# Loading two more chunks of the second pass into expert-row slots, with six slots for the first 24 rows

## The chip, the cores and the metric

One core of a Trainium2 chip. The metric is the time of one execution on the device, in microseconds (us). All data is 32-bit floating point.

## What is computed

A two-layer decoder trunk for 256 prompt tokens and 32 sample tokens of width 1024. Layer 0 mixes tokens with a gated MLP (`z = gelu(x @ w_in)`, split into u and v, v normalised and mixed over positions, `(u * mixed) @ w_out`), layer 1 with a short convolution. Each is followed by an expert mixer, which is where most of the bytes go:

```python
q = (xb @ w_query).reshape(PEER_BLOCK, PEER_HEADS, 2, D_HALF)
s = jnp.einsum('thpd,hpkd->thpk', q, sub_keys)
sv, si = lax.top_k(s, TOPK_HALF)
cand = sv[:, :, 0, :, None] + sv[:, :, 1, None, :]
cv, ci = lax.top_k(cand..., TOPK)
idx = i1 * N_KEYS + i2
g = jax.nn.softmax(cv, axis=-1)
a = jax.nn.gelu(jnp.einsum('thkd,td->thk', expert_u[idx], xb))
out = jnp.einsum('thk,thkd->td', g * a, expert_v[idx])
```

Each token picks 16 experts of 16384 for each of 8 heads, and needs the u vector and the v vector (1024 numbers each) of every one.

## The kernel before, in words

**Tiles, items, turns.** Tokens lie in three tiles: 0 and 1 with 128 prompt tokens each, 2 with the 32 sample tokens. An *item* or *expert row* is one gather by GpSimd (line 679): for each of 128 partitions the u and v vector of one chosen expert, 2 x 1024 numbers, 1 MiB in all, into a slot of `uvring`, which has 8 slots. There are 576: 128 for tile 0 of layer 0, then 128 for tile 1, 32 for tile 2 (the tokens' heads folded over the partitions), and the same in layer 1. For row n, VectorE multiplies the u half with the tokens and sums (`dot`, line 1392), ScalarE applies gelu, the gate and makes a diagonal matrix (lines 1016, 1024, 1028), and TensorE multiplies the diagonal with the v half into an accumulator (`weigh`, line 726, 8 matmuls). The last of them increments `v_tensor`, which frees the slot. A planner at import (`plan_steps`) hands out all other work of VectorE, ScalarE and TensorE (the dense layers, the routing) to turns: in turn p an engine does item p's work and then its planned steps; on TensorE the planned steps come first. Each engine takes its list in order.

**Passes and chunks.** The weights are read as chunks of 1 MiB, `w_chunks[c]`, a matrix block of 1024 rows by 256 columns. Pass 0 (layer 0, tile 0) uses chunks 0 to 31: 0 to 7 for v, 8 to 15 for u, 16 to 23 for the output projection, 24 to 31 for the queries. Pass 1 (layer 0, tiles 1 and 2) uses the same matrices as chunks 32 to 63, pass 2 and 3 do layer 1. Pass 0 comes ahead of the items; the later passes are spread over the turns of the items before them. Five chunks of a layer stay in `kept` for both its passes (in layer 0 chunks 1, 5, 12, 30, 31, so 33, 37, 44, 62, 63 aren't loaded). SP, in one queue and in the order of the numbers, issues the loads (line 624) and waits before each for the last use of the place it goes to. `plan_homes` gives the places. The `wring` of two holds chunks 34 and 35, then 36 and 38, then 39 and 40, and so on; chunk 32 goes to the arena. In pass 0, while no expert rows are there, slots of `uvring` hold weight chunks as well: slots 2 to 7 the early ones (chunk 22 is last in slot 2, chunk 23 in slot 3), and slots 0, 1, 4, 5, 6, 7 the query chunks 24 to 29.

**The start of the stream.** GpSimd issues row n into slot n % 8. The first eight wait for the slot's last chunk; the later ones for `v_tensor` of row n-8. Rows 0, 1 to 7, and 8 to 15 wait also for their indices, which VectorE's routing of the first head gives in three portions. Meanwhile TensorE finishes the queries of pass 0 (query blocks 2k and 2k+1 use chunk 24+k), and from turn 11 on does, for chunk c of pass 1, the v block of tile 1 (line 769, 16 matmuls at 128x256) and the quarter matmuls of tile 2 (`vq`, line 745, 16 small matmuls): c = 4, that is chunk 36, stands in turn 20, and c = 6, chunk 38, in turn 25. In turn p `weigh(p)` comes behind them. Between a quarter matmul group and the next v block lie two or three weighings.

The slot of a row is written three times in the kernel: in GpSimd's loop, in TensorE's `weigh` (line 711) and in VectorE's `dot` (line 1390).

Of the kernel before, what the change touches and what calls it, by code (L numbers as in the profile page):

```python
# [28 lines left out]
HEADS, NKEYS, TOPK = 8, 128, 16  # L29
# [21 lines left out]
PASS_CHUNK0 = [sum(len(LAYER_CHUNKS[l]) for l, _ in PASSES[:n]) for n in range(len(PASSES) + 1)]  # L51
# [8 lines left out]
RING = 8  # L60
DIAGS = 8
TILE_ITEMS = [HEADS * TOPK, HEADS * TOPK, FHEADS * TOPK]
ITEMS = [(l, t, i) for l in range(LAYERS) for t in range(NT) for i in range(TILE_ITEMS[t])]
ITEM0 = {(l, t): ITEMS.index((l, t, 0)) for l in range(LAYERS) for t in range(NT)}
LAST = {lt: n + TILE_ITEMS[lt[1]] - 1 for lt, n in ITEM0.items()}


def plan_homes():

    places = [("slot", s) for s in (5, 6, 7, 2, 3, 4)] + [("ring", r) for r in range(WRING)]
    queries = [("slot", s) for s in (0, 1, 4, 5, 6, 7)]
    home, uses, counts = [], {}, {"early": 0, "query": 0, "ring": 0}

    def take(what, of):
        counts[what] += 1
        return of[(counts[what] - 1) % len(of)]

    for n in range(PASS_CHUNK0[-1]):  # L80
        c = n - max(p for p in PASS_CHUNK0 if p <= n)
        kept = KEPT[0 if n < PASS_CHUNK0[2] else 1]
        if c in kept:
            at = ("kept", kept.index(c))
        elif n == PASS_CHUNK0[1]:
            at = ("arena", 0)
        elif n < 24:
            at = take("early", places)
        elif n < PASS_CHUNK0[1]:
            at = take("query", queries)  # L90
        else:
            at = take("ring", [("ring", r) for r in range(WRING)])
        home.append(at)
        uses.setdefault(at, []).append(n)
    first = [n for n in range(24) if home[n][0] != "kept"][len(places)]
    return home, uses, first


HOME, USES, PREFETCHED = plan_homes()


def scores_of(l, t):
# [350 lines left out]
def trunk(nc, x_tok, w_chunks, rows, ln_gain, ln_bias, w_s, b_s, conv_w, conv_state, sub_keys,  # L453
          expert_uv, ident_c, iota_c, fold_c, tril_c, smask_c,
          y_tok, v_rows, conv_prompt, conv_sample):
    with ExitStack() as ctx:
        def sb(name, shape, dt=F32):
            return ctx.enter_context(nc.sbuf_tensor(name, shape, dt))

        def sem(name):  # L460
            return ctx.enter_context(nc.semaphore(name))
# [6 lines left out]
        uvring = sb("uvring", [P, RING, 2 * D])  # L468
# [96 lines left out]
        uv_landed = [sem(f"uv_landed{r}") for r in range(RING)]  # L565
# [3 lines left out]
        v_tensor, acc_read = sem("v_tensor"), sem("acc_read")  # L569
# [8 lines left out]
        def wait_group(e, key):  # L578
            e.wait_ge(group_done, G[key][0])
# [16 lines left out]
        def wait_unused(e, n):  # L596

            kind, what = CHUNK_AFTER[n]
            if kind == "part":
                e.wait_ge(part_used, what)  # L600
            else:
                wait_group(e, what)
# [60 lines left out]
        @block.gpsimd  # L663
        def _(pool):
            for n, (l, t, i) in enumerate(ITEMS):
                if n < TOPK:

                    if n < 2:
                        pool.wait_ge(hastened, n + 1)
                    elif n == 8:  # L670
                        pool.wait_ge(routed, 1)
                elif i % TOPK == 0 and (l, t, i // TOPK) in ROUTES:
                    pool.wait_ge(routed, ROUTES.index((l, t, i // TOPK)) + 1)
                if ("slot", n) in USES:
                    wait_unused(pool, USES["slot", n][-1])
                if n >= RING:

                    pool.wait_ge(v_tensor, n - RING + 1)
                pool.indirect_dma_start(  # L679
                    uvring[:, n % RING, :], None, expert_uv,  # L680
                    bass.IndirectOffsetOnAxis(ap=idx[t][:, i:i + 1], axis=0),
                ).then_inc(uv_landed[n % RING], 16)

        @block.tensor
        def _(pe):
# [22 lines left out]
            def weigh(n):  # L708

                l, t, _ = ITEMS[n]  # L710
                first, last, row = n == ITEM0[l, t], n == LAST[l, t], uvring[:, n % RING, :]
                if first and n:
                    pe.wait_ge(acc_read, list(LAST).index((l, t)))
                pe.wait_ge(diag_ready, n + 1)
                if t == 2:

                    for q in range(4):
                        mm = nc.tensor.matmul(acc[32 * q:32 * q + 32, 0:256], diag[:, n % DIAGS, 0:32],  # L718
                                              row[:, D + 256 * q:D + 256 * (q + 1)], start=first, stop=last)
                else:  # L720


                    for c in range(2):
                        for i in range(2):
                            j = i if c == 0 else 1 - i
                            mm = nc.tensor.matmul(acc[64 * j:64 * j + 64, 512 * i:512 * (i + 1)],  # L726
                                                  diag[64 * i:64 * i + 64, n % DIAGS, :],
                                                  row[64 * i:64 * i + 64, D + 512 * c:D + 512 * (c + 1)],
                                                  start=first, stop=last)
                mm.then_inc(v_tensor, 1)  # L730
# [18 lines left out]
            def do(k):  # L749
                kind = k[0]  # L750
                if kind == "xT":
                    _, l, which, t, j = k
                    wait_norm(pe, which, l, t, j)
                    pe.wait_ge(ident_landed, 16)
# [5 lines left out]
                    mm.then_inc(group_done, 1)  # L760
                elif kind == "v":
                    _, c, t = k
                    n = 0 if t == 0 else 1
                    w = chunk(n, c)
# [7 lines left out]
                elif kind == "vq":  # L772

                    _, c = k
                    w = chunk(1, c)
                    if c == 0:
# [130 lines left out]
            for p in range(-1, TURNS):  # L907


                for k in PLAN["PE"].get(p, []):  # L910
                    do(k)
                for n in (p - 1, p):
                    if 0 <= n < len(ITEMS) and (n in ITEM0.values()) == (n == p - 1):
                        weigh(n)
# [152 lines left out]
        def _(dve):  # L1067
# [319 lines left out]

            def dot(n):
                _, t, i = ITEMS[n]
                slot, c = n % RING, n % (2 * TOPK)  # L1390
                dve.wait_ge(uv_landed[slot], 16 * (n // RING + 1))
                nc.vector.scalar_tensor_tensor(  # L1392
                    out=uvring[:, slot, 0:D], in0=uvring[:, slot, 0:D], scalar=1.0, in1=xn[t][:, :],
                    op0=ALU.mult, op1=ALU.mult, accum_out=a_raw[:, c:c + 1]).then_inc(dotted, 1)
# [28 lines left out]
            for p in range(TURNS):  # L1423

                if p in ITEM0.values():
                    l, t, _ = ITEMS[p]
                    wait_norm(dve, "ffn", l, t)
                    if t == 2:
                        dve.wait_ge(xn2_spread, (FOLD - 1) * (l + 1))
                if p < len(ITEMS):  # L1430
                    dot(p)
                for lt, end in LAST.items():
                    if p == end + 2 and lt != (1, 2):
                        add_sum(*lt)
                for k in PLAN["DVE"].get(p, []):
                    do(k)
# [55 lines left out]
```

## Time and profile before

| | |
|---|---|
| median of 3 runs | 1762.87 us (1762.39 to 1763.18) |
| the profiled execution | 1762.12 us |
| its span, first to last instruction | 1760.3 us |
| mean granted TensorE clock | 0.816 of full speed |
| moved by DMA | 720.99 MB, of it 604.02 by the gathers |
| busy: TensorE, VectorE, ScalarE, GpSimd | 76%, 61%, 37%, 35% of the span |

The profile is of one execution. Its page cuts the span in 40 equal slices of 44 us. In the groups by line, "idle before" is the time that the engine stood idle just before the instructions of the group, with what ended most of it. In the timeline each row is an instruction or several alike in a run, with its start, its duration, and in brackets the idle time before it and what ended that. All times count from the start of the span.

### The profile page before, as it was taken

The numbers are of one execution on the slowest core, as the hardware profiler recorded it, in microseconds if no ns is written. First come the engines' busy times: TensorE is split into PE (matmuls) and PEld (weight loads), VectorE is DVE, ScalarE is ACT, GpSimd is POOL, SyncE is SP. The second block draws the span as 40 slices with busy tenths as digits, with TensorE's granted clock in tenths as the row PEclk, the third lists the DMA queues.
The fourth block names the chain that finished last, engine by engine and source line by source line (L and its number), as shares of the span: only waits on it lengthen the run. The fifth ranks groups of instructions, "written<-read, shape, count | busy, mean of one in ns | idle before, by whom it ended". The sixth has DMA issues, their size and how long they took to land.

```text
span 1760.3 us, 23612 instructions
## 1 busy us (share of the span) xinstructions
PE 1332.2 (76%) x8384; PEld 646.9 (37%) x8384; DVE 1082.5 (61%) x2638; ACT 653.7 (37%) x2126; POOL 622.1 (35%) x580
## 2 busy tenths in 40 slices
PE   8999998898868767887654598787795666676643
PEld 7985555554534433451110265244441111111100
DVE  1358668555656555556676756677567766666454
ACT  1115444234334323333444533326343434333343
POOL 0014334334334332333444343334343434434341
PEclk9999999999978998886655699898986766667755
DMA  9979999999999999999999999999999999999996
GB/s 375 405 278 397 403 420 421 421 420 422 420 421 421 421 420 421 419 420 421 419 413 421 405 422 421 421 421 421 421 409 418 418 421 421 421 421 412 422 410 280
DMA packets 101335, 720.99 MB, mean 410 GB/s; under 512 B 12129, under 2 KB 12897, under 8 KB 14017
## 3 DMA queue, kind: packets, MB, share of 16 engines
q0 software_dynamic: 82944, 604.02, 83.0%
q1 hardware_dynamic: 17760, 114.81, 15.9%
q8 instruction: 66, 1.08, 0.3%
q10 hardware_dynamic: 512, 0.66, 0.2%
q14 instruction: 53, 0.43, 0.1%
HBM read 717.93 MB, written 1.52 MB: 409 GB/s over the span
## 4 chain that ended last, share of the span: by engine, by line
DMA 53%; PE 31%; DVE 6%; ACT 5%; issue 3%; POOL 1%; DVEq 0%; ACTq 0%; POOLq 0%
DMA uvring<-expert_uv_dram,idx 51%; PE psum L726 11%; PE psum L737 9%; DVE uvring L1392 4%; PE psum L873 4%; PE psum L769 3%; DMA wring<-w_chunks_dram 2%; POOL uvring L679 1%; ACT diag L1028 1%; ACT wgt L1024 1%; PE psum L894 1%; ACT a_gelu L1016 1%; PE psum L745 1%; PE psum L759 1%; PE psum L808 1%
## 5 line engine op out<-in xcount | busy, mean ns | idle before, releaser
L1392 DVE SCALAR_TENSOR_TENSOR uvring<-uvring,xn 128x1024 f32<-128x1024 f32 x576 | 704.8, 1225 | 542.6 <-DMA uvring<-expert_uv_dram,idx 536.2
L679 POOL DMA_INDIRECT uvring<-expert_uv_dram,idx x576 | 621.9, 1080 | 1114.4 <-PE psum L726 861.3
L726 PE MATMUL psum<-uvring,diag 64*64 64x512 f32 x4096 | 680.1, 757 | 307.8 <-ACT diag L1028 285.6
L1016 ACT ACTIVATE a_gelu<-a_raw 128x1 f32<-128x1 f32 x576 | 116.4, 202 | 870.3 <-DVE uvring L1392 869.8
L726 PEld LDWEIGHTS psum<-uvring,diag 64*64 64x64 f32 x4096 | 130.3, 153 | 731.2 <-ACT diag L1028 635.1
L737 PEld LDWEIGHTS psum<-xT,wring 128*128 128x128 f32 x1440 | 196.0, 199 | 68.2 <-issue 60.9
L737 PE MATMUL psum<-xT,wring 128*128 128x160 f32 (+1 forms) x1440 | 214.1, 304 | 3.0 <-DMA wring<-w_chunks_dram 3.0
L1028 ACT ACTIVATE diag<-twin,wgt 128x64 f32<-128x64 f32 x512 | 178.1, 348 | 48.6 <-ACT wgt L1024 2.2
L1024 ACT ACTIVATE wgt<-a_gelu,gate 128x1 f32<-128x1 f32 x576 | 169.7, 295 | 20.9
L718 PE MATMUL psum<-uvring,diag 128*32 128x256 f32 x512 | 67.1, 629 | 93.6 <-ACT diag L1028 83.8
L737 PEld LDWEIGHTS psum<-xT,kept 128*128 128x128 f32 x512 | 69.6, 201 | 22.2 <-issue 21.4
L923 ACT ACTIVATE arena<-psum 128x160 f32<-128x160 f32 (+2 forms) x160 | 45.8, 286 | 83.0 <-PE psum L737 44.0
L737 PE MATMUL psum<-xT,kept 128*128 128x128 f32 (+1 forms) x512 | 75.8, 305 | 0.0
L873 PE MATMUL psum<-wring,arena 128*128 128x256 f32 x288 | 70.8, 402 | 3.5 <-DMA wring<-w_chunks_dram 3.3
L718 PEld LDWEIGHTS psum<-uvring,diag 128*32 128x32 f32 x512 | 13.3, 141 | 149.0 <-ACT diag L1028 134.9
L873 PEld LDWEIGHTS psum<-wring,arena 128*128 128x128 f32 x288 | 56.4, 200 | 25.4 <-issue 11.3
L1392 DVE DVE_READ_ACCUMULATOR uvring<-uvring,xn 128x1 f32 x576 | 47.4, 82 | 0.0
L737 PE MATMUL psum<-xT,uvring 128*128 128x128 f32 x352 | 42.8, 282 | 0.7 <-ACT xT L941 0.7
L737 PEld LDWEIGHTS psum<-xT,uvring 128*128 128x128 f32 x352 | 41.8, 198 | 0.9 <-ACT xT L941 0.9
L808 PE MATMUL psum<-x,ident 64*128 64x512 f32 x56 | 33.2, 697 | 10.3 <-DMA x<-rows_dram 5.3
L1125 DVE FIND_INDEX8 ti<-tv,scores 128x8 uint32<-128x128 f32 x144 | 38.4, 284 | 0.3 <-issue 0.3
L1016 ACT ACT_TABLE_LOAD x29 | 37.2, 1283 | 0.5
(142 smaller groups left out, 846.3 us busy)
## 6 DMA issues: line engine op xcount, KB each, us to landing
wring<-w_chunks_dram SPq DMA_DIRECT2D x68, 1024.0 KB, 9.5
uvring<-w_chunks_dram SPq DMA_DIRECT2D x23, 1024.0 KB, 12.3
kept<-w_chunks_dram SPq DMA_DIRECT2D x10, 1024.0 KB, 13.6
uvring<-expert_uv_dram,idx POOLq DMA_INDIRECT x576, 16.2
x<-x_tok_dram SPq DMA_DIRECT2D x2, 512.0 KB, 5.0
uvring<-ln_gain_dram SPq DMA_DIRECT2D x1, 1024.0 KB, 27.7
uvring<-ln_bias_dram SPq DMA_DIRECT2D x1, 1024.0 KB, 28.3
keys<-sub_keys_dram SPq DMA_DIRECT2D x2, 512.0 KB, 18.5
```

The lines of the kernel that those rows point to most:

```text
L679: pool.indirect_dma_start(uvring[:, n % RING, :], None, expert_uv, bass.IndirectOffsetOnAxis(ap=idx[t][:, i:i + 1], axis=0),).then_inc(uv_ ...
L718: mm = nc.tensor.matmul(acc[32 * q:32 * q + 32, 0:256], diag[:, n % DIAGS, 0:32], row[:, D + 256 * q:D + 256 * (q + 1)], start=first, stop ...
L726: mm = nc.tensor.matmul(acc[64 * j:64 * j + 64, 512 * i:512 * (i + 1)], diag[64 * i:64 * i + 64, n % DIAGS, :], row[64 * i:64 * i + 64, D ...
L737: mm = nc.tensor.matmul(bank(key, WIDTH[n]), w[:, k, j * P:(j + 1) * P], act[:, k, 0:cols], start=(k == 0), stop=(k == KD - 1))
L769: mm = nc.tensor.matmul(bank(k, WCOLS, ROWS[t]), xT[:, kk, LCOL[t]:LCOL[t] + ROWS[t]], w[:, kk, :], start=(kk == 0), stop=(kk == KD - 1))
L808: nc.tensor.matmul(bank(k), matrix, values, start=True, stop=True).then_inc(group_done, 1)
L873: mm = nc.tensor.matmul(bank(key, WCOLS, ROWS[t]), act[:, h * KD + kk, LCOL[t]:LCOL[t] + ROWS[t]], w[:, kk, :], start=(h == 0 and kk == 0) ...
L923: nc.scalar.activation(out, bank(key, n, rows), func).then_inc(scalar_read, 1)
L1016: nc.scalar.activation(a_gelu[:, c:c + 1], a_raw[:, c:c + 1], ACT.Gelu_apprx_tanh).then_inc(gelu_done, 1)
L1024: nc.scalar.mul(wgt[:, c:c + 1], a_gelu[:, c:c + 1], gate[t][:, i:i + 1]).then_inc(weighed, 1)
L1028: nc.scalar.mul(diag[:, n % DIAGS, 0:32 if t == 2 else 64], fold[:, :] if t == 2 else twin[:, :], wgt[:, c:c + 1]).then_inc(diag_ready, 1)
L1392: nc.vector.scalar_tensor_tensor(out=uvring[:, slot, 0:D], in0=uvring[:, slot, 0:D], scalar=1.0, in1=xn[t][:, :], op0=ALU.mult, op1=ALU.mu ...
```

## The change

Chunks 36 and 38, the fifth and seventh of the second pass, no longer go to the weight ring but to slots 2 and 3 of `uvring`. The first 24 expert rows go round the other six slots, 0, 1, 4, 5, 6, 7. From row 24 on all eight are used, in the order 2, 0, 1, 4, 5, 6, 7, 3 for n % 8 from 0 to 7. `ROW_HAD[n]` is the row that was in the slot before, or None, in which case GpSimd waits for the last chunk in it; `NTH[n]` counts the rows of the slot. So row 24 is the first in slot 2 and waits for chunk 36 to be used, row 31 the first in slot 3 and waits for chunk 38. The other chunks of the second pass keep their place in the ring, each pair one step earlier: 39 and 40 follow 34 and 35.

```diff
@@ plan_homes
         elif n == PASS_CHUNK0[1]:
             at = ("arena", 0)
+        elif n in (PASS_CHUNK0[1] + 4, PASS_CHUNK0[1] + 6):
+            at = ("slot", 2 + (n == PASS_CHUNK0[1] + 6))
         elif n < 24:
@@
+def plan_slots():
+    six, eight = (0, 1, 4, 5, 6, 7), (2, 0, 1, 4, 5, 6, 7, 3)
+    slots = [six[n % 6] if n < 24 else eight[n % 8] for n in range(len(ITEMS))]
+    had, nth, last, count = [], [], {}, {}
+    for n, slot in enumerate(slots):
+        had.append(last.get(slot))
+        last[slot] = n
+        count[slot] = count.get(slot, 0) + 1
+        nth.append(count[slot])
+    return slots, had, nth
+
+SLOT, ROW_HAD, NTH = plan_slots()
@@ GpSimd
-                if ("slot", n) in USES:
-                    wait_unused(pool, USES["slot", n][-1])
-                if n >= RING:
-                    pool.wait_ge(v_tensor, n - RING + 1)
+                if ROW_HAD[n] is None:
+                    wait_unused(pool, USES["slot", SLOT[n]][-1])
+                else:
+                    pool.wait_ge(v_tensor, ROW_HAD[n] + 1)
                 pool.indirect_dma_start(
-                    uvring[:, n % RING, :], None, expert_uv,
+                    uvring[:, SLOT[n], :], None, expert_uv,
...
-                ).then_inc(uv_landed[n % RING], 16)
+                ).then_inc(uv_landed[SLOT[n]], 16)
@@ TensorE, weigh
-                first, last, row = n == ITEM0[l, t], n == LAST[l, t], uvring[:, n % RING, :]
+                first, last, row = n == ITEM0[l, t], n == LAST[l, t], uvring[:, SLOT[n], :]
@@ VectorE, dot
-                slot, c = n % RING, n % (2 * TOPK)
-                dve.wait_ge(uv_landed[slot], 16 * (n // RING + 1))
+                slot, c = SLOT[n], n % (2 * TOPK)
+                dve.wait_ge(uv_landed[slot], 16 * NTH[n])
```

## Rows read from the trace of the kernel before

**Rows 1.** The page: rate in its 40 slices, two groups by line.

```profile
GB/s 375 405 278 397 403 420 421 421 420 422 420 421 421 421 420 421 419 420 421 419 413 421 405 422 421 421 421 421 421 409 418 418 421 421 421 421 412 422 410 280
...
L1392 DVE SCALAR_TENSOR_TENSOR uvring<-uvring,xn 128x1024 f32<-128x1024 f32 x576 | 704.8, 1225 | 542.6 <-DMA uvring<-expert_uv_dram,idx 536.2
L679 POOL DMA_INDIRECT uvring<-expert_uv_dram,idx x576 | 621.9, 1080 | 1114.4 <-PE psum L726 861.3
```

**Rows 2.** Windows: stretch, length; PE, PEld, DVE, ACT, POOL busy (instructions); clock; DMA share, GB/s.

```profile
112.50:117.50 5.00, 4.59 (x40) 4.30 (x38) 2.61 (x16) 0.93 (x3) 0.88 (x1) 1.00 0.01 5
117.50:125.00 7.50, 7.09 (x64) 7.05 (x64) 6.33 (x27) 2.13 (x6) 2.07 (x3) 1.00 0.53 158
125.00:155.00 30.00, 28.84 (x232) 21.10 (x230) 23.10 (x66) 15.85 (x47) 14.16 (x12) 1.00 0.97 381
155.00:170.00 15.00, 12.25 (x84) 6.70 (x84) 14.40 (x54) 5.93 (x22) 5.61 (x5) 0.89 1.01 423
170.00:185.00 15.00, 15.00 (x110) 8.22 (x106) 13.45 (x32) 5.86 (x21) 6.42 (x6) 1.00 0.95 349
185.00:196.40 11.40, 11.40 (x81) 7.26 (x80) 7.11 (x19) 7.50 (x21) 5.02 (x4) 1.00 1.01 426
196.40:221.00 24.60, 24.60 (x180) 13.07 (x180) 13.94 (x44) 9.67 (x32) 8.50 (x8) 1.00 1.01 420
221.00:258.00 37.00, 35.44 (x228) 19.69 (x220) 25.04 (x55) 17.02 (x48) 15.50 (x14) 1.00 1.01 421
```

**Rows 3.** Timeline: SP's loads of chunks 34/35, 36, 38, 40; VectorE behind the projection.

```profile
98.01 0.98 SPq L624 DMA_DIRECT2D wring<-w_chunks_dram  x2
...
181.67 0.33 SPq L624 DMA_DIRECT2D wring<-w_chunks_dram  x1
...
190.03 0.33 SPq L624 DMA_DIRECT2D wring<-w_chunks_dram  x1
...
211.45 0.33 SPq L624 DMA_DIRECT2D wring<-w_chunks_dram  x1
...
102.90 0.42 DVE L1356 TENSOR_TENSOR x<-x,psum 128x256 f32<-128x256 f32 x1 [6.02 <-PE psum L873]
```

**Rows 4.** Timeline of GpSimd: the gathers of rows 4, 6 to 9, 24 and 27.

```profile
126.60 0.94 POOL L679 DMA_INDIRECT uvring<-expert_uv_dram,idx  x1 [0.30 <-issue]
...
131.20 0.94 POOL L679 DMA_INDIRECT uvring<-expert_uv_dram,idx  x1 [2.31 <-PE psum L737]
134.77 0.93 POOL L679 DMA_INDIRECT uvring<-expert_uv_dram,idx  x1 [2.64 <-PE psum L737]
141.44 1.35 POOL L679 DMA_INDIRECT uvring<-expert_uv_dram,idx  x1 [5.74 <-PE psum L726]
143.09 1.76 POOL L679 DMA_INDIRECT uvring<-expert_uv_dram,idx  x1 [0.30 <-issue]
...
184.68 1.94 POOL L679 DMA_INDIRECT uvring<-expert_uv_dram,idx  x1 [0.30 <-PE psum L726]
...
192.53 1.53 POOL L679 DMA_INDIRECT uvring<-expert_uv_dram,idx  x1 [0.30 <-issue]
```

**Rows 5.** Line 679, issue to landing: row 8; rows 0 to 35; row 27.

```profile
DMA to landing us min/median/max: 6.1/6.1/6.1
...
DMA to landing us min/median/max: 5.4/10.8/16.6
...
DMA to landing us min/median/max: 14.3/14.3/14.3
```

**Rows 6.** Timeline of VectorE: the first normalisation of pass 1.

```profile
151.47 1.39 DVE L1251 SCALAR_TENSOR_TENSOR xn<-x,rstd,psum 128x512 f32<-128x512 f32 x2 [4.92 <-PE psum L808]
```

**Rows 7.** Timeline of TensorE: first v block; quarter matmuls of chunks 36 and 38.

```profile
162.14 5.41 PE L769 MATMUL psum<-arena,xT 128*128 128x256 f32 x16
...
195.43 1.07 PE L745 MATMUL psum<-wring,xT 128*32 128x256 f32 x16
...
210.32 1.07 PE L745 MATMUL psum<-wring,xT 128*32 128x256 f32 x16
```

## The prediction

> **What bounds the kernel now.** I read the page's slices first: from the sixth on, nearly every slice moves about 420 GB/s, and only the first five and the last fall far behind [rows 1]. The groups by line agree: VectorE's dot products wait 536 us in all for gathered expert rows, and GpSimd waits 861 us for a slot that TensorE has yet to free [rows 1]. So the long middle of the kernel is paced by bytes, and a chunk or a row (1 MiB, 1.049 MB each) costs 1.049 MB / 421 GB/s = 2.49 us of it. I call that a unit. A unit moved into time in which the DMA would stand still is worth 2.49 us; time in which it stands still and did not before costs itself.
>
> Then the early stretch by windows [rows 2]. The reader should see a hole: from 112.5 to 117.5 us 5 GB/s, and 158 GB/s up to 125. It comes about because the SP queue, after the ring loads of chunks 34 and 35 at 98 us, waits for chunk 34 to be used, which is the second pass's business, and issues nothing until 181.67 [rows 3]; and because GpSimd by then has at most the indices of row 0. The other thing to see is TensorE: 15.00 of 15 us busy from 170 to 185, 11.40 of 11.4 and 24.60 of 24.6 up to 221. From the first v block at 162 to 221 TensorE sets the pace, the DMA is just behind it (349 GB/s in 170 to 185), and only then are both full [rows 2].
>
> **Part by part.** (1) *Chunks 36 and 38.* Slots 2 and 3 last held chunks 22 and 23, used by the last output-projection matmuls; VectorE adds their result at 102.90 [rows 3]. SP reaches them right behind chunks 34 and 35 (0.98 us of issues from 98.01), so both go out by 103, nothing is queued behind them that mattered, and the loads ahead of them have drained at 112.5, where the rate falls to 5 GB/s. They fill 112.5 to 117.5. Row 0 of the gathers, issued 116.62, isn't delayed: its own data start later than 117.5 (below). Worth 2 x 2.49 = 5.0 us. What each later load gains: chunks 39 and 40 inherit the ring places that 36 and 38 had, so 39 goes out at 181.67 in place of 36, and 40 at 190.03 in place of 38 and not at 211.45 [rows 3]; from chunk 41 on (it waits for chunk 39's use in either kernel) everything is as before. TensorE waits for none of these chunks before 221, so earlier weights save it nothing. Nor is there an extra instruction: as many loads, gathers and matmuls as before.
>
> (2) *Rows 4 to 7.* They lose slots that were free. Row 4 now waits for chunk 28's query blocks (slot 6) and row 5 for chunk 29's (slot 7). Those frees are the 131.20 and 134.77 at which rows 6 and 7 go out now, so rows 4 and 5 slip to these times (row 4 from 126.60), and row 3, which gets chunk 27's slot, by 1 us or so. Rows 6 and 7 slip to the release of rows 0 and 1, the 141.44 and 143.09 of today's rows 8 and 9 [rows 4]. Rows 4 and 5 still land in time: a gather on an idle queue takes 5.4 (the least) to 6.1 us (row 8) [rows 5], so row 5 is there at 140.5. Row 6 lands at 147.5, row 7 between 150 and 151.5. Cover: VectorE has a gap from 146.6 to 151.47, where it waits 4.92 us for TensorE's gain row before it can normalise [rows 6]. Row 7's dot product (1.2 us, plus 0.4 for the reciprocals behind it) must end before that: it ends between 151.7 and 153.1. So VectorE, which is full from 155 to 170 (14.40 of 15 us [rows 2]), and behind it TensorE's first v block, now at 162.14 [rows 7], come 0.2 to 1.7 us late. I take 1.0.
>
> (3) *Rows 8 to 23 on six slots.* Each is now issued when TensorE has weighed row n-6, not n-8. TensorE weighs two or three rows, then spends 4.8 us on v blocks. So the issue of row n moves by two weighings, some 6 us, and its landing by up to as much, yet it stays ahead of its own weighing: a row issued at the weighing of row n-6 has until the weighing of row n, at least 12 us, and needs 5.4 at least and 10.8 at the median of rows 0 to 35 [rows 5]. I book nothing on TensorE for it; without that cover a late row would cost its lateness.
>
> (4) *Row 24.* GpSimd takes its queue in order, and row 24 goes to slot 2, which holds chunk 36 until that chunk's quarter matmuls, 195.43 + 1.07 us, are through [rows 7]. Now row 24 goes out at 184.68 and rows 25 to 27 by 192.53 [rows 4]; all four are held back to 196.4 + 0.4 (issue) + 1.0 (slide of 2) = 197.8 and after. Row 31 likewise waits for chunk 38's use, 210.32 + 1.07 [rows 7]; of the seven rows 24 to 30 that are out by then over two are still to be moved, so that wait is covered.
>
> **The sum, as a ledger of units.** From 112.5 to 196.4 us the windows give 0.03 + 1.19 + 11.43 + 6.35 + 5.24 + 4.86 = 29.1 MB, that is 27.7 units, and to 221 us another 10.3 MB or 9.9 units: 37.6 [rows 2]. Changed: everything that may be issued before row 24 is rows 0 to 23 and chunks 36, 38, 39, 40, 28 units, and it is through at about 198. The next data is row 24's. A row alone lands 5.4 to 6.1 us after its issue, of which 2.49 is transfer; so the data start 3.3 us after the issue, at 201.1. From there to 221 are 19.9 us, 8.0 units: 36.0 in all. The shortfall is 1.6 units, **3.9 us**. In other words the 5.0 us are won, and 8.9 us of new standstill (131 to 147 for want of rows, and 198 to 201 for want of a permitted one) are paid. By 221 both versions have issued the same rows and chunks, and since the DMA is full then (421 GB/s from 221 to 258 [rows 2], and about that in nearly all slices after), nothing gives the 3.9 us back.
>
> The profiled execution took 1762.12 us (span 1760.3), the median is 1762.87, 0.75 above. 1762.12 + 3.9 = 1766.0, beside the median 1766.8.
>
> The restart of an idle queue is the term on which a page bears. The rows show 3.3 us beyond the transfer. The Trainium skill, "DMA: Bandwidth & Descriptors", section "Anatomy of one DMA — SWDGE (gpsimd) path", puts the fixed part of such a DMA at about 2.0 us; by it, as an estimate, the sum would be 2.6 us. The traces' 5.4 to 6.1 us for 1.049 MB stand against that here, and the sum goes by them.
>
> Bounds: a slide of 0.2 to 1.7 us gives 3.1 to 4.6; a restart of 2.9 (row of 5.4 us) to 3.6 (6.1) gives 0.4 less or 0.3 more; a slack that a later stretch has after all, or a row that TensorE must wait for, 1 to 2 us either way. The forecast case runs from +2 to +6.5.
>
> **Rivals.** *A: the win stands (faster).* The 5.0 us of the hole are kept, because the DMA isn't what binds up to 221: TensorE's pace is, and the rows come in time. It decides if the DMA, at 221, has no more backlog than it has now. For it: TensorE without idle time [rows 2]. Against: by the ledger the same issue times leave 1.6 units more to move, and the DMA is full from 185 on. Time 1762.9 - 5.0 = 1757.9. The Trainium skill, same page, "Rules for kernel authors", says to issue a DMA early and wait late so that its fixed cost overlaps; by that rule, this is the outcome. The trace agrees so far that there is idle DMA time ahead for the two loads [rows 2]. Chance 0.13.
>
> *B: it evens out.* The slide is near 0.2, since row 7 lands by 150, and the DMA, whose slices further on fall to 405 and 409 GB/s here and there [rows 1], catches up 1 to 3 us in such stretches. Between 0 and +3: 1764. Against: what TensorE waits for there are rows, which come later too. Chance 0.25.
>
> *C: TensorE starves (much slower).* Rows 24 to 27 go out as a burst behind chunk 40. Row 27, issued 201.6, with the 14.3 us that today's row 27 takes [rows 5], is there at 215.9; the dot product (1.2 [rows 1]), weight and diagonal (an estimated 1.1) take 2.3 more: 218.2, against 213 at which TensorE, with the slide of 1.0, wants it (it is weighed third behind the matmuls that end at 211.4 [rows 7]). TensorE, full until the weights' next stage, would lose 5 on top of the slide: +6, and with the longest landing of rows 0 to 35, 16.6 us [rows 5], +8.3: 1769 to 1771. It decides once row 27 takes over 10 us to land. Against it: behind a queue just run dry the burst drains in order, row 27 by 212. Chance 0.12.
>
> *D: the loads don't come early,* because SP stands at an earlier wait. Then only the six slots count, worse than the forecast; but SP passed chunks 34 and 35 at 98.7 and the next waits are met by 102.9. Some +9 (3.9 and the 5.0 not won), chance 0.01.
>
> **Numbers.** About 0.2% (3.5 us) is what a measurement of this kernel tells from none. The forecast case has 0.49; three quarters of it lie above +3.5. Slower 0.50 (0.37 of the forecast case, 0.12 of C, 0.01 of D), same 0.37 (0.12 of the forecast case, 0.25 of B), faster 0.13 (A). The range reaches down through B to 1761 and up to C's 1771; it leaves out A.
>
> **What would show it.** Right: windows at 112.5 to 117.5 near 421 GB/s; loads at about 99 and 103; rows 6 and 7 issued at 141.4 and 143; the first v block at 163; a GpSimd wait of about 8 us before row 24, released by the quarter matmuls at about 197.4, and the DMA rate dipping for 2 to 3 us behind 198; landings from row 36 on some 4 us later than now. Wrong: landings of row 40 as now or earlier (A, B); TensorE idle on diagonals between 205 and 221 (C). The forecast fails first where it books nothing on TensorE, or if a row on an idle queue starts sooner than 3.3 us.

## The result, and the profile after

The changed kernel takes 1764.89 us (median of 20 runs) against 1762.75 us (20 runs): ratio 1.0014, 95% interval 1.0007 to 1.0020, +2.1 to +2.5 us. That is within the 0.2% that the prediction calls no difference, on its slow side. The forecast of 1766.8 us was 1.9 us too high; its range held the time.

The profiled execution of the changed kernel took 1765.20 us, its span is 1763.4 us, 3.1 more than before. Lines 679, 726, 737, 745, 769 and 1392 of before are now 698, 745, 756, 764, 788 and 1411.

The page's rates answer to [rows 1]. The third slice, with the hole, has 332 GB/s for 278; the fourth and fifth have 348 and 382 for 397 and 403. What was won in one slice (54) was lost in the next two, and a little more (70).

```profile
GB/s 373 404 332 348 382 420 421 421 421 421 420 421 421 421 421 421 421 417 422 418 414 421 398 422 421 421 421 419 421 407 418 416 421 421 421 421 413 422 408 280
```

The windows of the changed kernel, with the columns and stretches of [rows 2]:

```profile
112.50:117.50 5.00, 4.26 (x36) 4.09 (x36) 3.02 (x19) 1.20 (x4) 1.07 (x1) 1.00 0.90 375
117.50:125.00 7.50, 7.43 (x66) 7.46 (x67) 6.27 (x25) 2.26 (x5) 1.87 (x2) 1.00 0.55 177
125.00:155.00 30.00, 28.50 (x232) 20.76 (x232) 23.14 (x66) 15.54 (x47) 11.43 (x11) 1.00 0.88 325
155.00:170.00 15.00, 12.29 (x84) 6.37 (x84) 13.83 (x51) 5.77 (x20) 5.03 (x5) 0.89 1.01 423
170.00:185.00 15.00, 15.00 (x110) 8.22 (x106) 11.14 (x31) 6.21 (x21) 5.90 (x6) 1.00 0.93 324
185.00:196.40 11.40, 11.40 (x85) 7.38 (x88) 6.58 (x12) 7.07 (x19) 1.66 (x2) 1.00 0.99 412
196.40:221.00 24.60, 24.60 (x180) 12.95 (x180) 14.60 (x48) 9.65 (x32) 12.69 (x13) 1.00 0.97 389
221.00:258.00 37.00, 35.30 (x228) 19.68 (x220) 25.11 (x55) 16.45 (x46) 15.47 (x14) 1.00 1.01 420
```

Multiplied out against [rows 2], the balance of data moved since 112.5 us, changed kernel less kernel before, runs: +1.85 MB at 117.5 us, +0.3 at 155, -0.1 at 185, -0.2 at 196.4, -1.0 at 221, and -1.0 at 258. The last two say that the gap stays, because the two are at 421 and 420 GB/s from there on. 1.0 MB are 2.4 us at 421 GB/s, near the measured difference. From other windows of the two traces the gap is 2.4 to 2.6 us at every mark from 258 to 680 us and 3.6 us at 1440; most of that step comes from 1000 to 1040 us, where the layers change.

The two early loads, and the gathers of rows 4 to 7 and 24, in the timelines of SP and GpSimd (the counterpart of [rows 3, 4]):

```profile
99.05 3.78 SPq L643 DMA_DIRECT2D uvring<-w_chunks_dram  x2
...
130.79 0.94 POOL L698 DMA_INDIRECT uvring<-expert_uv_dram,idx  x1 [4.18 <-PE psum L756]
134.36 0.94 POOL L698 DMA_INDIRECT uvring<-expert_uv_dram,idx  x1 [2.64 <-PE psum L756]
140.53 0.94 POOL L698 DMA_INDIRECT uvring<-expert_uv_dram,idx  x1 [5.23 <-PE psum L745]
141.77 1.44 POOL L698 DMA_INDIRECT uvring<-expert_uv_dram,idx  x1 [0.30 <-issue]
...
196.66 0.94 POOL L698 DMA_INDIRECT uvring<-expert_uv_dram,idx  x1 [9.70 <-PE psum L764]
```

Row 24 is held 9.70 us by the quarter matmuls of chunk 36 (line 764), with rows 25 to 27 behind it. Its mark in the windows is the one stretch from 196.4 to 200 us, the kernel before first, then the changed one. Two short windows of the changed kernel show when the rate is back:

```profile
196.40:200.00 3.60, 3.60 (x30) 0.96 (x26) 1.55 (x8) 1.08 (x4) 1.87 (x2) 1.00 1.02 426
...
196.40:200.00 3.60, 3.60 (x27) 0.85 (x27) 1.31 (x3) 0.19 (x2) 2.74 (x3) 1.00 0.74 237
...
199.00:199.50 0.50, 0.50 (x6) 0.14 (x2) 0.50 (x1) 0.00 (x0) 0.36 (x1) 1.00 0.49 180
199.50:200.00 0.50, 0.50 (x3) 0.01 (x1) 0.50 (x3) 0.04 (x1) 0.50 (x1) 1.00 0.97 410
```

TensorE's side, beside [rows 7]:

```profile
162.38 5.02 PE L788 MATMUL psum<-arena,xT 128*128 128x256 f32 x16
...
195.28 1.07 PE L764 MATMUL psum<-uvring,xT 128*32 128x256 f32 x16
```

The first v block starts 0.2 us later than before and is shorter, and chunk 36's quarter matmuls come 0.15 us earlier than before. The whole stream runs a little ahead in this trace: row 0 was issued at 116.21 us, in the kernel before at 116.62. TensorE never lacks a row between 162 and 221 us.

### The profile page after: what moved, and what is told of

The parts are those of the page before. It is cut to its first block, busy times and chain, and to the rows that moved or that the text cites. A ratio compares the mean times of both kernels' runs of the same rounds, so it can differ in the third digit from the quotient of the medians.

```text
span 1763.4 us, 23612 instructions
## 1 busy us (share of the span) xinstructions
PE 1334.3 (76%) x8384; PEld 641.2 (36%) x8384; DVE 1083.3 (61%) x2638; ACT 653.8 (37%) x2126; POOL 618.6 (35%) x580
## 4 chain that ended last, share of the span: by engine, by line
DMA 54%; PE 28%; DVE 7%; ACT 6%; issue 3%; POOL 1%; DVEq 0%; ACTq 0%; POOLq 0%
DMA uvring<-expert_uv_dram,idx 53%; PE psum L745 10%; PE psum L756 9%; DVE uvring L1411 5%; PE psum L892 3%; PE psum L788 3%; POOL uvring L698 1%; ACT diag L1047 1%; ACT wgt L1043 1%; ACT a_gelu L1035 1%; ACT L1035 1%; PE psum L764 1%; PE psum L875 1%; PE psum L778 1%; DMA wring<-w_chunks_dram 1%
## 5 line engine op out<-in xcount | busy, mean ns | idle before, releaser
L745 PE MATMUL psum<-uvring,diag 64*64 64x512 f32 x4096 | 688.7, 764 | 310.5 <-ACT diag L1047 284.0
```

## The experiments

Every difference below is the ratio to runs of the kernel before on the same chip, less 1, times 1762.9 us. Beside it stands what the profile of the run had moved from 112.5 to 221 us, as one window (the "rate"); (363 - rate) x 108.5 / 421 turns it into us against the kernel before. Of the kernel before there is one trace, and the runs come from several chips; how far such a figure can be off is seen below at the run made twice.

**The changed kernel again.**

> The changed kernel again, beside the same runs of the kernel before as the three others. Ledger theory: the DMA engines are the bound from 196 us on, so what counts is the data moved by 221 us; the windows of its profile up to 221 us hold 0.97 MB less than before, 2.3 us, so +2.3 (ratio 1.0013). Rival P (TensorE's pace alone counts until 258 us): +0.2, the slide of the first v block.

Measured 1.0013 (1.0004 to 1.0022), +2.3 us. Rate 355: +2.1. TensorE's pace alone (the rival's +0.2) does not explain it.

**Six slots alone.** The function that gives the slots is kept, the two chunks go back to the ring:

```diff
-        elif n in (PASS_CHUNK0[1] + 4, PASS_CHUNK0[1] + 6):
-            at = ("slot", 2 + (n == PASS_CHUNK0[1] + 6))
```

> Only the six slots for rows 0 to 23; the chunks go as before, so rows 24 and 31 find slots 2 and 3 free. Ledger: in the changed profile 24.16 MB were moved from 112.5 to 185 us, of them 2.10 MB the two chunks in the hole; 22.06 MB are left against 24.22 before, so 2.16 MB or 5.1 us are missing at 185 and stay missing: +4.5 to +5.5. Rival P: 0, as the rows still come before TensorE weighs them. Rival W (the whole cost is row 24's wait for chunk 36): 0.

Measured 1.0033 (1.0021 to 1.0045), +5.8 us. Rate 342: +5.4. Both rivals, which had 0, are out: the six slots cost by themselves, and more than the change as a whole.

**The hole alone.** Eight slots, the loads at 99 and 103 us into slots 2 and 3, their data dropped. The blocks of chunks 36 and 38 compute with another chunk's weights, so part of the output is another:

```diff
+        elif n in (PASS_CHUNK0[1] + 4, PASS_CHUNK0[1] + 6):
+            at = ("kept", 1)
...
+                if n in (PASS_CHUNK0[1] + 4, PASS_CHUNK0[1] + 6):
+                    s = 2 + (n == PASS_CHUNK0[1] + 6)
+                    wait_unused(sp, USES["slot", s][-1])
+                    sp.dma_start(uvring[:, s, :]..., w_chunks[c]).then_inc(slot_landed[s], 16)
+                    return
...
+                if n in (2, 3):
+                    pool.wait_ge(slot_landed[n], 16 * (len(USES["slot", n]) + 1))
```

> Eight slots as before; chunks 36 and 38 are loaded at 99 and 103 us into slots 2 and 3, their data is dropped (rows 2 and 3 wait only for the landing), and v blocks 4 and 6 of pass 1 compute with chunk 5's weights in kept, so that part of the output is another. Chunks 39 and 40 follow 34 and 35 in the ring. Ledger: two units out of the stream into idle time, 2 x 2.49 = -5.0, a little less (-4) where the queue runs dry before 196 us. Rival P: 0. Rival W: -5.0.

Measured 0.9975 (0.9966 to 0.9984), -4.4 us. Rate 384: -5.4. Its trace keeps about 5.5 us up to 680 us and has 3.5 from 1040 on, behind the change of layers; what takes part of the lead there stays open.

**Two loads fewer.** The same without the two loads.

> As the run with the hole filled, but chunks 36 and 38 aren't loaded at all (v blocks 4 and 6 of pass 1 use chunk 5's weights). Ledger: the loads at 99 and 103 us stand in time that was idle, so leaving them out brings nothing more: -4 to -5, within 0.5 us of that run. If loads in the hole delay the loads of the queries or row 0, this one is faster than that one by the delay. Rival P: 0.

Measured 0.9969 (0.9957 to 0.9981), -5.5 us. The intervals of the two runs overlap, so no cost of the loads in the hole can be told from none.

The window from 112.5 to 221 us of the kernel before, the changed kernel, the six slots alone and the hole alone, in four fences:

```profile
112.50:221.00 108.50, 103.76 (x778) 67.70 (x780) 80.93 (x253) 47.87 (x149) 42.65 (x36) 0.98 0.91 363
221.00:400.00 179.00, 163.34 (x1088) 96.30 (x1080) 114.86 (x262) 64.15 (x207) 66.81 (x58) 0.96 1.01 421
```

```profile
112.50:221.00 108.50, 103.48 (x778) 67.23 (x778) 78.60 (x248) 47.72 (x146) 39.64 (x37) 0.98 0.91 354
221.00:400.00 179.00, 163.07 (x1096) 94.23 (x1088) 117.33 (x265) 63.78 (x207) 68.13 (x58) 0.97 1.01 421
```

```profile
112.50:221.00 108.50, 102.13 (x761) 66.80 (x764) 76.06 (x238) 45.13 (x139) 43.23 (x36) 0.98 0.87 342
221.00:400.00 179.00, 163.03 (x1076) 94.15 (x1068) 118.37 (x272) 65.71 (x214) 58.94 (x57) 0.94 1.01 421
```

```profile
112.50:221.00 108.50, 103.47 (x778) 66.94 (x778) 81.51 (x254) 47.64 (x149) 40.72 (x37) 0.98 0.97 384
221.00:400.00 179.00, 167.17 (x1116) 96.68 (x1109) 116.84 (x267) 65.25 (x211) 73.76 (x61) 0.96 1.01 421
```

The reader is to see the last number of each: 363, 354, 342, 384 up to 221 us, and 421 in all four behind it.

**Row 24 unblocked.** The change, but row 26 is the first in slot 2 and row 32 the first in slot 3. The list `order` holds the slots, the oldest first:

```diff
-    slots = [six[n % 6] if n < 24 else eight[n % 8] for n in range(len(ITEMS))]
+    order, slots = [0, 1, 4, 5, 6, 7], []
+    for n in range(len(ITEMS)):
+        if n in {26: 2, 32: 3}:
+            order.insert(0, {26: 2, 32: 3}[n])
+        slots.append(order.pop(0))
+        order.append(slots[-1])
```

> The change, but the six slots go on until row 25; row 26 is the first in slot 2 and row 32 the first in slot 3, so no row stands in GpSimd's queue for chunk 36 or 38 while an older slot is free. Ledger: rows 24 and 25 go out at about 191 and 192 us and not at 196.7, and the rate from 196.4 to 221 us rises from 389 to about 421 GB/s, 0.8 MB or 1.9 us: +0.1 to +1.2 against the kernel before, where the change has +2. Rival C (the wait costs nothing, as TensorE has the rows in time): +2, as the change.

Measured 0.9999 (0.9990 to 1.0008), -0.2 us; rate 360: +0.8. From 185 to 221 us it moves 417 GB/s for the changed kernel's 396 (the second line here):

```profile
185.00:221.00 36.00, 36.00 (x257) 19.97 (x249) 22.34 (x63) 16.62 (x51) 15.52 (x15) 1.00 1.01 417
...
185.00:221.00 36.00, 36.00 (x261) 20.33 (x260) 21.19 (x60) 16.72 (x50) 14.34 (x15) 1.00 0.97 396
```

The wait costs some 2 us, all that the change loses.

**Chunks 34 and 35 in the slots instead,** run twice. The list above with {21: 2, 25: 3}, and

```diff
-        elif n in (PASS_CHUNK0[1] + 4, PASS_CHUNK0[1] + 6):
-            at = ("slot", 2 + (n == PASS_CHUNK0[1] + 6))
+        elif n in (PASS_CHUNK0[1] + 2, PASS_CHUNK0[1] + 3):
+            at = ("slot", 2 + (n == PASS_CHUNK0[1] + 3))
```

> Chunks 34 and 35 go to slots 2 and 3 and 36 and 38 to the ring, all four before 105 us. The slots are free at 181.5 and 189.8 us, so row 21 is the first in slot 2 and row 25 the first in slot 3, in an order of the oldest slot first. Ledger: the hole's 5 us are won, what the six slots cost up to 185 us (5.1) stays, row 24's wait (1 to 2) is gone: -1 to +0.5. Rival W (row 24's wait is most of the cost): -3 or better.

> Chunks 34 and 35 in slots 2 and 3 once more, for the interval. Its first profile had moved 0.4 MB more than the kernel before at 400 us (-0.9) and 0.1 MB less at 1720 us, its runs said +1.6 with 0 to +3.2: ledger says -1 to +1.

Measured 1.0009 (1.0000 to 1.0018), +1.6, and 1.0005 (0.9996 to 1.0014), +0.9. Nothing is won, though the slots are back 15 and 21 us earlier than in the change. The first lies above the expected -1 to +0.5 and above what its profile says (rate 367, -1.0; the second has 358, +1.3): two executions of one kernel, here on two chips, can differ by 2 us in this account. Part of that may be a lead of the whole stream. In the first trace row 0 is issued at 115.30 us, in the second at 116.38, and row 21 at 180.74 and 182.15, while the two executions differ by only 0.5 us.

**One chunk,** chunk 34 in slot 2, seven slots [0, 1, 3, 4, 5, 6, 7], slot 2 back with row 21, and in a second run with row 22. Lines 702, 749 and 768 of these kernels are the gather, the weighing and the quarter matmuls.

> Only one chunk in a slot: chunk 34 in slot 2, so the ring takes 35 and 36 and one load is won in the hole; seven slots until row 20, row 21 first in slot 2. Ledger: 2.5 us won; rows 4 to 7 slip by one place each (row 7 from 134.8 to 140.6), which costs about 2 us around 142 us, and nothing stands for row 24: -1.5 to 0. If the cost of slots grows faster than by the slot (idle queue only at six), up to -2.5.

> One chunk (34) in slot 2, seven slots, and slot 2 comes back in with row 22 and not 21. In the first run of this kind row 21 stood in GpSimd's queue for chunk 34's quarter matmuls (181.5 us) while its old slot had been free since 177, and 0.6 MB were lost from 175 to 190 us. Ledger: +0.7 MB at 170 us stay: -0.7 to -1.7. If it is +2 as the first run, the row in the queue wasn't the cause.

Measured 1.0014 (1.0005 to 1.0023), +2.5, a miss; and 1.0002 (0.9993 to 1.0011), +0.4, above the expected -0.7 to -1.7 as well. The first shows in small what row 24's wait is. GpSimd's timeline of it:

```profile
176.02 1.59 POOL L702 DMA_INDIRECT uvring<-expert_uv_dram,idx  x1 [2.80 <-PE psum L749]
181.53 0.94 POOL L702 DMA_INDIRECT uvring<-expert_uv_dram,idx  x1 [3.92 <-PE psum L768]
```

Row 21 waits for chunk 34's quarter matmuls (line 768) until 181.53. Row 20, at 176.02, was released by row 13's weighing; row 14's followed it at once (the two stand in one run of 16 matmuls), so row 21 could have gone at 177.9. The place of a slot in the order must be at or behind its release. The second run moves the slot by one row and is 2 us better, though still not below the kernel before, as hoped.

**Which rows the six slots cost.** Three runs with the chunks as before: six slots for rows 0 to 7, for rows 8 to 23, for rows 18 to 23.

```diff
+    order, slots = [0, 1, 4, 5, 6, 7], []
...
+        if n in {8: 2, 9: 3}:
...
+    order, slots = list(range(RING)), []
...
+        if n == 8:
+            order = [0, 1, 4, 5, 6, 7]
+        if n in {24: 2, 31: 3}:
...
+    order, slots = list(range(RING)), []
...
+        if n == 18:
+            order = [4, 5, 6, 7, 0, 1]
+        if n in {24: 2, 31: 3}:
```

> The six slots alone, and only for rows 0 to 7; rows 8 and 9 take slots 2 and 3 with nothing to wait for. Chunks as before. Ledger: with six slots for 24 rows 1.74 MB of the 2.33 MB missing at 258 us were missing at 155 us already, 4.1 of 5.5 us; so this has most of it, +3 to +4.1. Rival (the later rows' thin queue, 170 to 196 us, is the cost): +1.4 or less.

> The six slots alone, but only for rows 8 to 23; rows 0 to 7 have all eight. Chunks as before. In the run with six slots for all of them 2.33 MB were missing for good; with six for rows 0 to 7 alone the missing 0.94 MB were fetched after 170 us, where the kernel before is below 350 GB/s. If the cost is that rows 0 to 7 come late and six slots can't catch up (theory now), then without the early delay only what the thin queue loses from 170 to 190 us is left, 0.5 MB: +1 to +2. If six slots at rows 8 to 23 cost by themselves: +4 to +5.5.

> The six slots alone, and only for rows 18 to 23; rows 0 to 17 go round all eight, chunks as before. New theory (storage): up to 190 us TensorE's pace frees the slots and the DMA engines wait for free places, so what has been fetched when they turn full for good is rows weighed plus the slots then in use; being two slots short at that moment is two units, whatever came before: +4 to +5.5, as six slots for all 24 rows (+5.6) and for rows 8 to 23 (+4.9). Rival (the loss builds up over all the rows that have six slots, some 0.3 us a row): +1 to +2.

Measured: rows 0 to 7 1.0009 (1.0000 to 1.0018), +1.6; rows 8 to 23 1.0029 (1.0018 to 1.0039), +5.1; rows 18 to 23 alone 1.0028 (1.0018 to 1.0037), +4.9. The first two went against what I expected of them. Late early rows cost little, and six slots cost their full price however short they last, if they last past 185 us. The windows, in the same order:

```profile
112.50:165.00 52.50, 47.35 (x371) 35.45 (x372) 41.74 (x149) 22.55 (x67) 22.71 (x19) 0.97 0.79 304
165.00:185.00 20.00, 20.00 (x150) 10.84 (x148) 17.45 (x43) 8.17 (x28) 7.39 (x6) 1.00 1.02 420
112.50:221.00 108.50, 103.36 (x778) 66.55 (x778) 79.21 (x249) 48.01 (x145) 44.00 (x37) 0.98 0.90 364
```

```profile
112.50:165.00 52.50, 47.67 (x371) 36.15 (x372) 41.88 (x149) 22.65 (x68) 18.73 (x17) 0.97 0.81 308
165.00:185.00 20.00, 20.00 (x150) 10.84 (x148) 15.24 (x40) 8.23 (x28) 6.71 (x6) 1.00 0.85 311
112.50:221.00 108.50, 103.03 (x770) 66.98 (x774) 76.02 (x238) 46.08 (x141) 39.86 (x36) 0.98 0.88 345
```

```profile
112.50:165.00 52.50, 47.69 (x371) 35.89 (x372) 41.92 (x149) 22.65 (x68) 20.68 (x18) 0.97 0.85 336
165.00:185.00 20.00, 20.00 (x150) 10.84 (x149) 15.22 (x40) 8.07 (x29) 5.35 (x5) 1.00 0.72 262
112.50:221.00 108.50, 102.93 (x770) 66.57 (x774) 75.97 (x238) 45.84 (x141) 40.86 (x36) 0.98 0.88 347
```

The first starts 0.9 MB behind the kernel before (304 GB/s up to 165 us for its 322), then fetches 420 GB/s where the kernel before has 366, and at 221 us is level, 364. The kernel before from 165 to 185 us:

```profile
165.00:185.00 20.00, 20.00 (x149) 10.99 (x147) 18.31 (x44) 7.96 (x28) 6.54 (x6) 0.98 0.97 366
```

The third starts 0.7 MB ahead (336) and ends 1.7 MB behind (347). The start says nothing about the end.

## Why it came out so

**The account that fits all runs.** Up to about 185 us TensorE sets the pace: 20.00 of 20 us busy from 165 to 185 in all these kernels, and it is the weighings that free the places. The DMA engines fetch whatever there is a place for, and what was late is caught up (rows 0 to 7 on six slots, above). At about 185 us they turn full for good (in the kernel before 349 GB/s up to that mark and 426 behind it [rows 2]), and from then on a place gives nothing more. So what counts is how much may lie in memory at that moment: rows weighed, plus the places for rows and chunks. In the kernel before these are 8 row slots and 2 ring places (chunks 35 and 36). In the changed kernel they are 6 row slots and 4 chunk places (the ring with 35 and 39, slots 2 and 3 with 36 and 38): the same ten units. The hole is filled, and the win can't be kept, because the places that hold it are taken from the rows. Six slots for rows and two for chunks is 8 in all, two units or 5.0 us less (measured 4.9 to 5.8). Two places more, which is what the hole alone has because 36 and 38 need none there, is -5.0 (measured -4.4 and -5.5). Chunks 34 and 35 in the slots are again ten units (7 rows, 35, 36 and 38), 0 (measured +0.9 and +1.6), and so is one chunk (+0.4). What is left of the change is row 24's wait, +2. That the account holds for these arrangements, within the 2 us of one profile, is shown; that about 185 us is the moment is read from the windows and from the runs with six slots for rows 0 to 7 and 18 to 23. The running balance agrees: of what is missing at 221 us, six slots alone lack 5.4 of 5.5 us at 185 already, rows 8 to 23 4.4 of 4.7, rows 18 to 23 3.3 of 4.1. In the changed kernel it is 0.2 of 2.3, and the rest comes behind 185 us, most of it at row 24's wait. The 1.6 us of the former stay open: its trace is level with the kernel before at 680 us, and behind by 1.2 to 2.2 us from 1040 on, after the change of layers.

**The prediction, point by point.** *The hole* (its part 1) was right: two loads from 99.05 us, 375 GB/s where there were 5 (near 421 was forecast), worth 4.4 us alone where 5.0 was booked. *Rows 4 to 7* (2): the issues came where forecast or up to 1.3 us sooner (130.8, 134.4, 140.5, 141.8). The slide of TensorE's first v block was sized 1.0 us and measured 0.2, the low end of its bounds. One block later TensorE stands 0.15 us ahead of the kernel before; as this whole trace runs 0.4 us ahead, a slide of some 0.3 us is left (an estimate). *Rows 8 to 23 on six slots* (3): that nothing is lost by them on TensorE held in the change (36.00 of 36 us busy from 185 to 221). With six slots alone TensorE did lack a row, for 1.10 us at 214.79, but the 5.4 us were missing by 185. What failed is the place of the price. The prediction paid for the six slots at 131 to 147 us, where the rows come late; the run with six slots for rows 0 to 7 shows that this is caught up, and the run with rows 18 to 23 that depth at 185 us is what costs 5 us. The sum counts all that may be issued before row 24, wherever the standstill lies, and so did not suffer from it. *Row 24* (4) was right in mechanism: released by line 764 at 196.66 after 9.70 us (about 8 was forecast), rate 237 GB/s around it, and 2.5 us between the change and the run that unblocks it. *Row 31's wait* is 4.04 us in the trace and costs next to nothing (415 GB/s from 200 to 221 us for before's 419), as forecast.

*The sum* was 3.9 us for a measured gap of 2.3 at 221 us. It was made with the right measure, units moved by 221 us, after which nothing gives them back (421 GB/s). Its excess of 1.6 lies in two terms that were mis-sized. Row 24 was to go out at 197.8 and went at 196.66, since the slide of 1.0 us was hardly there; that is 1.1 us. And the data were to flow 3.3 us after its issue, at 201.1; the rate is back at 410 GB/s from 199.5 us, 2.8 us after the issue, which is the other 0.5. With one trace of the kernel before, 0.5 us is as fine as this can be read. VectorE takes rows 24 and 27 as soon as they land:

```profile
202.60 1.22 DVE L1411 SCALAR_TENSOR_TENSOR uvring<-uvring,xn 128x1024 f32<-128x1024 f32 x1 [1.89 <-DMA uvring<-expert_uv_dram,idx]
...
210.45 1.23 DVE L1411 SCALAR_TENSOR_TENSOR uvring<-uvring,xn 128x1024 f32<-128x1024 f32 x1 [0.21 <-DMA uvring<-expert_uv_dram,idx]
```

From row 24's issue at 196.66 to 202.60 are 5.9 us, in the 5.4 to 6.1 of [rows 5]; less 2.49 of transfer that is 3.4. The rate is back sooner than that; rows 24, 25 and 26 were all out by 199.14. The 2.0 us and transfer of the Trainium skill, "DMA: Bandwidth & Descriptors", section "Anatomy of one DMA — SWDGE (gpsimd) path", would have made it 4.4 by an estimate; this trace disagrees, and the rows decide. That the prediction's estimate by that page, 2.6 us, lies nearer to the measured gap than 3.9 is luck: the release of row 24 came 1.1 us sooner than both sums have it.

*The chances.* Half stood on slower by over 0.2%, and the outcome, +0.14%, was in the case with 0.37. Of the forecast case most lay above +3.5 us, so the mechanism was right and its most likely size was not; the measured 2.1 to 2.5 lies at the low end of that case and also within the 0 to +3 of rival B. B was right in one half, the slide near 0.2. Its other half, that the DMA catches up later, did not occur: the gap is 2.4 to 2.6 us from 258 to 680 us and no smaller at 1440. Rival A had the win kept: the hole alone shows what it would have been with places to spare. Rival C, TensorE without rows, did not occur: 24.60 of 24.60 us busy from 196.4 to 221. It was not far: C decides once row 27 takes over 10 us to land, and it was issued at 201.03 and taken at 210.45, 9.4 us later. Rival D fell with the loads at 99 us.

No version ran faster than the kernel before with the same outputs; the best of them, row 24 unblocked and one chunk with row 22, are equal to it.

## What to carry to other kernels

Moving a load into idle DMA time wins only if there is a place for it that nothing else would have filled by the moment from which the DMA engines are always full: count the places of that moment, not only the idle time before it. In a queue that is taken in order, put a slot back into rotation with the first row that would be issued after its release, not before it. To see where a small difference comes from, multiply out the windows of two traces into a running balance of data moved; from the mark at which both are full it hardly moves (here until the layers change at 1000 to 1040 us, where the changed kernel's steps by 0.7 us), so most of the time to explain lies before that mark.

## What was not expected of the hardware

The balance of data moved stays within 0.2 us for hundreds of microseconds once the DMA engines are full (2.4 to 2.6 us from 258 to 680 us for the changed kernel), while the gathers of GpSimd and the loads of SP mix. And two profiled executions of one kernel on two chips, chunks 34 and 35 in the slots, differed by 0.98 MB at 221 us (rates 367 and 358) and by 0.5 us in their times (1762.70 and 1763.16 us): below about 2 us one profile of this kernel is no evidence by itself. The 2.3 us of the change stand on the times of 20 and 11 runs; its two profiles, 354 and 355 GB/s, agree with them.
